# The exponents of the decays: from a GpSimd product and wide fp32 matmuls to narrow matmuls on broadcast gate columns

**Trace summary.** The page is one execution under the profiler, slowest core; times in us unless marked ns, Lnnn a source line. Parts: engine busy times, 40 slices in busy tenths (PEclk is TensorE's granted clock), DMA queues, the critical chain, the costliest instruction groups (busy, mean ns, idle before and its releaser), DMA issues.

```text
span 2353.6 us, 37658 instructions; the slowest of 8 cores (2315.9 to 2353.6 us)
## 1 busy us (share of the span) xinstructions
PE 1917.4 (81%) x13915; PEld 1021.8 (43%) x13915; DVE 795.1 (34%) x1408; ACT 766.4 (33%) x1564; POOL 420.5 (18%) x477
## 2 busy tenths in 40 slices
PE   4979969999568778776777775298996999979998
PEld 2434454444225445443455654144443444454443
DVE  2232222332334544544454533222234232131311
ACT  1222232221354444453554441024354121131211
POOL 1010100010121222222312234222232010100101
PEclk9989989999778889888999885598998999999999
DMA  8941132152300000004000017364067820120201
GB/s 158 193 118 36 37 101 63 46 126 45 92 18 4 6 28 6 6 9 48 10 6 18 6 38 164 99 147 155 28 171 178 179 81 19 63 82 1 90 1 54
DMA packets 66009, 160.50 MB, mean 68 GB/s; under 512 B 15395, under 2 KB 33315, under 8 KB 60806
## 3 DMA queue, kind: packets, MB, share of 16 engines
q1 hardware_dynamic: 48886, 107.12, 14.1%
q0 software_dynamic: 16944, 50.97, 13.2%
HBM read 168.37 MB, written 42.65 MB: 90 GB/s over the span
## 4 chain that ended last, share of the span: by engine, by line
PE 67%; DVE 9%; ACT 7%; DMA 6%; issue 6%; POOL 3%; another core or an unknown queue 1%; SPq 0%; DVEq 0%; ACTq 0%; POOLq 0%
PE ps L507 14%; PE ps L510 14%; PE ps L527 12%; PE ps L595 5%; PE ps L938 5%; DVE acc L1377 2%; PE ps L945 2%; PE ps L971 2%; ACT P L1188 1%; DVE nmax L1508 1%; PE ps L747 1%; DMA hB<-h_d 1%; PE ps L709 1%; PE ps L752 1%; DMA obC<-ob_d 1%
## 5 line engine op out<-in xcount | busy, mean ns | idle before, releaser
L507 PE MATMUL ps<-hT,wup 128*128 128x512 bf16 (+1 forms) x1760 | 373.0, 357 | 35.2 <-DVE hT L1284 20.2
L510 PE MATMUL ps<-hT,wup 128*128 128x512 bf16 (+1 forms) x1760 | 366.3, 352 | 0.0
L527 PE MATMUL ps<-wdn,actT 128*128 128x512 bf16 x1496 | 331.3, 382 | 23.6 <-DMA wdn<-w_down 13.6
L1334 DVE TENSOR_TENSOR actT<-ps,sg 128x512 bf16<-128x512 f32 (+1 forms) x220 | 134.3, 612 | 538.5 <-PE ps L510 497.5
L1654 POOL TENSOR_TENSOR Xr<-Xr,tmp 128x1024 f32<-128x1024 f32 x51 | 119.6, 2344 | 1079.2 <-DVE tmp L1321 1035.1
L1038 ACT ACTIVATE sg<-ps 128x512 bf16<-128x512 f32 (+1 forms) x220 | 117.0, 533 | 504.6 <-PE ps L507 484.1
L507 PEld LDWEIGHTS ps<-hT,wup 128*128 128x128 bf16 x1760 | 162.5, 100 | 207.9 <-issue 49.2
L510 PEld LDWEIGHTS ps<-hT,wup 128*128 128x128 bf16 x1760 | 162.4, 100 | 172.1 <-issue 10.6
L595 PE MATMUL ps<-hB,wfm 128*128 128x512 bf16 (+1 forms) x840 | 198.5, 389 | 45.3 <-DMA hB<-h_d 37.6
L527 PEld LDWEIGHTS ps<-wdn,actT 128*128 128x128 bf16 x1496 | 145.4, 98 | 201.0 <-issue 33.5
L1377 DVE SCALAR_TENSOR_TENSOR acc<-st,convw,acc 128x512 f32<-128x512 f32 x144 | 119.1, 831 | 92.7 <-ACT acc L1085 43.6
(11 more groups left out here) (254 smaller groups left out, 2405.5 us busy)
## 6 DMA issues: line engine op xcount, KB each, us to landing
wup<-w_up POOLq DMA_DIRECT2D x22, 1024.0 KB, 17.6
x_d<-Xr SPq DMA_DIRECT2D x34, 512.0 KB, 4.2
Xr<-x_d SPq DMA_DIRECT2D x34, 512.0 KB, 4.2
Xn<-x_d SPq DMA_DIRECT2D x17, 512.0 KB, 4.9
Xn<-x_p SPq DMA_DIRECT2D x16, 512.0 KB, 6.7
Xr<-x_p SPq DMA_DIRECT2D x16, 512.0 KB, 4.4
y_p<-Xr SPq DMA_DIRECT2D x16, 512.0 KB, 2.7
wdn<-w_down POOLq DMA_DIRECT2D x4, 1536.0 KB, 48.5
```

Of the source, the lines that this page charges most:

```text
L507: x = e.matmul(bank(k, b, T), lhsT=k.wup[:, j, 0, c, :], rhs=k.hT[:, c, 0:T], start=(c == 0), stop=(c == 7))
L510: x = e.matmul(bank(k, b + 1, T), lhsT=k.wup[:, j, 1, c, :], rhs=k.hT[:, c, 0:T], start=(c == 0), stop=(c == 7))
L527: x = e.matmul(bank(k, b + hh), lhsT=k.actT[:, j, i * 128:(i + 1) * 128], rhs=k.wdn[:, j, hh * 512:(hh + 1) * 512], start=(j == 0), stop=( ...
L1334: e.tensor_tensor(out=k.actT[:, j, 0:T], in0=bank(k, (i % 3) * 2 + 1, T), in1=k.sg[i % 2][:, 0:T], op=ALU.mult).then_inc(*S['actT'].by(w, ...
```

**Old kernel.**

| | before |
|---|---|
| time, median of 3 runs | 2349.28 us |
| profiled execution: its time, its span | 2355.36 us, 2353.6 us |
| PE busy, share of the span | 1917.4 us, 81% |
| PEld busy (weight loads, overlap PE) | 1021.8 us, 43% |
| DVE busy | 795.1 us, 34% |
| ACT busy | 766.4 us, 33% |
| POOL busy | 420.5 us, 18% |
| stretch 860 to 1040 us: PE, PEld, POOL busy | 139.93, 89.35, 42.68 us of 180 |
| granted clock in that stretch, share of full speed | 0.86 |

**Reference program.**

```python
def gated_delta_chunked(q, k, v, g, beta, s0):
    ...
    gc = jnp.cumsum(g, axis=-1)
    ...
    decay = jnp.exp(jnp.where(incl, gc[..., :, None] - gc[..., None, :], -jnp.inf))
    k_beta = k * beta[..., None]
    m = jnp.where(strict, jnp.einsum('...id,...jd->...ij', k_beta, k) * decay, 0.0)
    ...
    qk = jnp.einsum('...id,...jd->...ij', q, k) * decay
    q_dec = q * jnp.exp(gc)[..., None]
    k_dec = k * jnp.exp(gc[..., -1:] - gc)[..., None]
```

**Patch.** Ug, its product on GpSimd and its semaphore are gone. VectorE makes ngcol, the negated gate columns, once for each group of four tiles. For each head TensorE takes a gate column, broadcast over 128 columns without a copy, as the weights and U as the moving operand, which gives the running sum of each column, and U as the weights and the broadcast negated column as the moving operand, which gives minus the running sum of each row. Bank 4 gets the mask (one bf16 matmul of 512 columns) and eight fp32 matmuls of 128 columns, bank 5 four. The waits on the last powers and the last Y of the tile before remain in TensorE's `dec`.

```diff
-    ra = Region(nc, a, r.at)
-    k.Ug, k.D2s = ra.put('Ug', [4, 128], F32), ra.put('D2s', [4, 128], F32)
+    k.D2s = Region(nc, a + 2048, r.at).put('D2s', [4, 128], F32)
...
     if step == 'dec':
-        q.wait_ge(*S['ug'].at(d))
+        q.wait_ge(*S['soft_v'].at('ng', gi))
         if d > 0:
             q.wait_ge(*S['pt'].at(d - 1, levels(d - 1)))
             q.wait_ge(*S['yw'].at(d - 1, levels(d - 1)))
...
-        e.matmul(bank(k, 4), lhsT=C(k, 'SL' + sfx), rhs=flat(k.Ug[:, :, :]), start=True, stop=False)
+        U = C(k, 'U' + sfx)
         mb = Cs(k, 'MB_s') if d == SAMPLE else Cb(k, 'MB_p')
-        e.matmul(bank(k, 4), lhsT=Cb(k, 'ident'), rhs=heads(mb), start=False, stop=True).then_inc(*S['dec_mm'].by('e', d))
-        e.matmul(bank(k, 5), lhsT=C(k, 'ones'), rhs=flat(k.Ug[:, :, :]), start=True, stop=True).then_inc(*S['dec_mm'].by('g', d))
+        e.matmul(bank(k, 4), lhsT=Cb(k, 'ident'), rhs=heads(mb), start=True, stop=False)
+        for h in range(4):
+            e.matmul(k.ps[:, 4, hcol(h)], lhsT=bc(k.gcol[sl][:, i, h:h + 1], [128, 128]), rhs=U, start=False, stop=False)
+            x = e.matmul(k.ps[:, 4, hcol(h)], lhsT=U, rhs=bc(k.ngcol[sl][:, i, h:h + 1], [128, 128]), start=False, stop=(h == 3))
+        x.then_inc(*S['dec_mm'].by('e', d))
+        for h in range(4):
+            x = e.matmul(k.ps[:, 5, hcol(h)], lhsT=bc(k.gcol[sl][:, i, h:h + 1], [128, 128]), rhs=U, start=True, stop=True)
+        x.then_inc(*S['dec_mm'].by('g', d))
...
@@ dve_soft
-        q.wait_ge(*S['ug'].at(last_of(gi - 2)))
...
+    q.wait_ge(*S['soft_v'].at('g', gi))
+    e.tensor_scalar(out=k.ngcol[sl][:, 0:nt, :], in0=k.gcol[sl][:, 0:nt, :], scalar1=-1.0, scalar2=None,
+                    op0=ALU.mult).then_inc(*S['soft_v'].by('ng', gi))
...
@@ pool_step
     if step == 'dec':
-        q.wait_ge(*S['soft_v'].at('g', gi))
-        if d > 0:
-            q.wait_ge(*S['lvl_mm'].at('pt', d - 1, levels(d - 1)))
-        e.tensor_tensor(out=k.Ug[:, :, :], in0=heads(C(k, 'U' + sfx)), in1=scal(k.gcol[sl][:, i, :]), op=ALU.mult).then_inc(*S['ug'].by(d))
         q.wait_ge(*S['d2s'].at(d))
```

More of the change, by code:

```diff
@@ L248, in declare @@
     k.gcol = [r.put('gcol%d' % i, [4, 4], F32) for i in range(2)]
+    k.ngcol = [r.put('ngcol%d' % i, [4, 4], F32) for i in range(2)]
     k.beta = [r.put('beta%d' % i, [4, 4], F32) for i in range(2)]
@@ L344, in declare @@
             'qkd', 'kdec', 'pw', 'yw', 'x2', 'vnew', 'tmps', 's_new', 'oz', 'nmax', 'ptD', 'rden', 'onorm', 'oaS', 'mm', 'state',
-            'zero', 'x_add', 'hist_in', 'hist_out', 'sqb', 'ug', 'd2b', 'd2i', 'y0', 'qd', 'kde', 'sqq', 'ob', 'kz', 'vz', 'qz',
+            'zero', 'x_add', 'hist_in', 'hist_out', 'sqb', 'd2b', 'd2i', 'y0', 'qd', 'kde', 'sqq', 'ob', 'kz', 'vz', 'qz',
             'cvz', 'ssb', 'zk', 'kdm', 'mT',
```

**Outcome.** Faster: a run takes 1.3% less time than it did.

The changed kernel takes 2321.05 us (median of 4 runs) where the kernel before, on the same chip and beside it, takes 2351.07 us. The ratio is 0.9874 with a 95% interval of 0.9851 to 0.9896: 1.3% or about 30 us faster.

The account below looks back on a forecast made before the run. No engine is full in the mixer; TensorE's fixed order is held by waits. Saving 38 us and adding 24 leaves 14 us, 10 counted after later waits: 2339 us, 8 times in 10 between 2322 and 2362 us.

Parts of the forecast that it names:

- the wait of 40 us: At each tile's `dec`, TensorE's 40.0 us of waiting for Ug goes, WT then holds `dec`; 38 us taken back.
- the price of the added work: In `dec`, 24 passes of 128 columns replace four of 512: 4.8 us against 3.4 per tile, 24 us more in all.
- later waits would take back 4 of the 14 us: After `dec`, waits for row maxima and VectorE's convolution take back part of TensorE's 14 us, so 10 us count.
- The feared way to the other side: In `dec`, weight loads of 190 to 338 ns pace passes: 51 us against 38 saved, about 2362 us; slower overall: chance 0.23.

**Why the time fell by 30 us and not by 10.**

The forecast was 2339 us: 38 us saved on a wait, 24 us of added work, 14 us left, of which 10 were counted. Measured were 2321.05 us, 30 us below the kernel before.

**The main cause** is that TensorE no longer stands idle in front of `dec`, the first step of each tile's preparation. Before, it waited there 39.5 us per core (mean of the eight cores of the profiled executions) for the product Ug from GpSimd, after 2.6 us; the stretch from the first `dec` to the start of the seventeenth became 33.8 us shorter. The wait alone was tested in both directions. Put back into the changed kernel, with the product made again and read by nobody, it takes the time to 1.0105 of the kernel before, against 0.9907 with the same product made and not waited for: some 46 us for the wait and the slower matmuls behind it. And with the old wide matmuls kept and the product only moved ahead of another operation in GpSimd's order, the time is 0.9828 of before; the changed kernel beside it has 0.9878, and the intervals overlap.

**That the wait of 40 us goes and one of about 2 us on WT, VectorE's last result of the tile before, remains** was right: 36.9 us were taken back, 38 forecast. (WT isn't an operand of `dec`, as I had it; it is made from a PSUM bank that `dec` overwrites.) The wait came from GpSimd's order, not from a lack of GpSimd: the product stood behind `obst`, an operation of the scan which itself waits for ScalarE.

**The step that failed is the price of the added work**, 24 narrow passes in place of four wide ones in each tile: "I take 4.8 us in the middle: 1.4 us more per tile, 24 us in all". It is 3.4 us in all (56.5 us for the 17 `dec` before, 59.9 after). I took 0.20 us for each of the 24 passes; they follow each other every 0.11 us. The narrow form does need 3.17 us at the fast clock where the wide one needs 2.21, 16.3 us more over 17 tiles, nearly all for its 3072 columns instead of 2048. But I priced it at the clock of the old `dec`, which was low because TensorE had just been idle, and that idleness was the very thing the change removes. Over its fastest, the wide `dec` lost 56.5 - 17 x 2.21 = 18.9 us to the low clock; the narrow one loses 59.9 - 17 x 3.17 = 6.0 us. That gives back 12.9 of the 16.3 us. Three runs show the link. With the wait put back, the median pass took 408 ns instead of 275 on core 0, and `dec` took 17.4 us more than before (73.1 against 55.7 us on cores 0 to 3): that, and not 3.4, is the price of the narrow form if the wait stays. The kernel as a whole was then about 25 us slower than before; that this is close to my 24 is in part luck. With the wide form and no wait, the median wide pass fell from 780 to 592 ns. With the old kernel and eight useless matmuls in the wait, `dec` fell from 56.5 to 42.7 us and the kernel became 0.3% faster than before, 0.9971 (0.9948 to 0.9994).

The granted clock in the stretch tells the same, 0.874 before and 0.895 after (mean of the cores): time at the lower of the two levels, 1.2 GHz against 2.4, became rarer. The Trainium skill says in "TensorE: Matmul & The Clock Gate", section "What's actually happening", that "the default state is throttled, and activity releases the throttle"; the run with useless matmuls agrees: in the same tile two wide passes took 1.10 us behind useless work and 2.08 us of idleness, and 2.04 us behind 4.27 us of idleness. The wait just in front isn't all of it: on every core three or four of the 17 narrow `dec` still took 3.7 to 5.8 us with no wait directly before them.

**That later waits would take back 4 of the 14 us** was wrong in effect, though of the right size: TensorE's other waits in the stretch rose from 126.0 to 129.0 us, but its other matmuls took 4.5 us less (482.3 against 486.8), at the higher granted clock. Idleness, `dec` within the stretch, other waits and other matmuls add up to the stretch: -36.9 + 4.6 + 3.0 - 4.5 = -33.8 us. The largest of the other waits, for the exponentials behind the row maxima and for the powers, kept their length (32.3 against 33.6 us, 24.8 against 24.6, slowest cores). GpSimd's freed time is no main cause: with the unused product made again and nobody waiting for it, the other waits were 129.8 us.

**The feared way to the other side**, passes paced by weight loads of 190 ns, didn't come: passes start 0.11 us apart, a quarter of the 0.43 us between wide passes. The record of a load is longer than that pace, since a load overlaps the one before it: eight of them take 0.97 us.

**Left open**: with the wide matmuls and no wait, `dec` is 15.4 us shorter than in the changed kernel, but the stretch is only 1.6 us shorter (667.6 against 669.2 us, one profiled execution each). Other waits are 2.9 us longer there and other matmuls 10.0 us, at a granted clock of 0.88 against 0.90; why the clock was lower stays open, and over all their executions the two kernels can't be told apart.

**What to carry to other kernels.**

Price added work at the clock it will run at, not at the clock of what it replaces: here the wait that went took with it slow matmuls behind it, which was worth 13 us on top of 37. The operand that GpSimd made for TensorE cost TensorE not the product's own duration, 1.0 us in the median, but the wait for its place in GpSimd's order, 39.5 us over 17 tiles. So look first whether such an operand can stand earlier there: that edit alone brought the time to 0.9828 of before, moving the work to TensorE to 0.9878 beside it, and the intervals overlap.

**What the runs showed of the hardware.**

Weights broadcast from one fp32 column over 128 load as fast as a stored matrix (in the changed kernel, record medians of 192 and 190 ns against 192 for U). Full 128x128 fp32 passes of 128 columns follow each other every 0.11 us at the fast clock, load included, and passes of 512 columns every 0.43 us: with a load for every 128 columns the price per column stayed the same. And useless work can pay: 128 matmuls of 379 ns (median) put into a wait made the kernel 0.3% faster (0.9948 to 0.9994 of the time).
